# A decoder layer on one core: the down product in three row groups with the samples inside, a reordered head, and post norms that multiply by the gain first

### Which function is being tuned?

```python
def decoder_layer(x, conv_prev, h0, win_k, win_v, mem_k, mem_v, p):
    ...
    hf = rmsnorm(x, p['g_ffn_pre'])
    f = (jax.nn.silu(hf @ p['w_gate']) * (hf @ p['w_up'])) @ p['w_down']
    x = x + rmsnorm(f, p['g_ffn_post'])
    return x, conv_new, h_new, new_k, new_v

def reference(x_prompt, x_sample, ...):
    ...
    # x_prompt: 1 x 1024 rows of 1024; x_sample: 8 x 4 = 32 rows of 1024; w_gate, w_up: 1024 x 2816; w_down: 2816 x 1024
    yp, pc, ph, pk, pv = decoder_layer(yp, conv0, h00, None, None, mk, mv, p)
    ys, sc, sh, sk, sv = decoder_layer(ys, state_conv[i], state_ssm[i], cache_win_k[i], cache_win_v[i],
                                       cache_mem_k[i], cache_mem_v[i], p)
```

### What was edited?

- The down product runs in three groups of 384, 384 and 288 columns instead of two of 512; the last holds 256 prompt rows and the 32 sample rows. The separate sample matmuls go. There are 144 units instead of 96, and w_down is read and split three times instead of twice.
- Three norms follow each group: three after the first, three after the second, three at the end (before: five inside the second half, four at the end).
- A post norm multiplies by the gain once the square sum is there and then multiplies by the inverse root and adds the row in one instruction (before: both factors first, then the sum).
- In the first five pairs the order is P6, P5, P7, P4, P3 instead of P6, P7, P5, P4, P3; the forms are made in another order, and P5's output is taken after P7's.

```diff
-SEQUENCE += [(p, q) for p in range(PAIRS) for q in PRODUCTS if p >= EARLY or q not in ("P1", "P2")]
+SEQUENCE += [(p, q) for p in range(EARLY) for q in ("P6", "P5", "P7", "P4", "P3")]
+SEQUENCE += [(p, q) for p in range(EARLY, PAIRS) for q in PRODUCTS]
...
-NU = 2 * KT * 6
-POSTS = (0, 1, 2, 3, 8, 4, 5, 6, 7)
-POST_AT = {6 * KT + a: q for q, a in enumerate((2, 3, 4, 5, 8))}
+GROUP_N = (384, 384, 288)
+GROUP_A = (384, 384, 256)
+NU = 3 * KT * 6
+POSTS = tuple(range(9))
+POST_AT = {6 * KT * (g + 1) + a: 3 * g + a - 2 for g in range(2) for a in (2, 3, 4)}
...
-    3: (("post", 8), ("weight", 6), ("s2", 4), ("s4", 4)),
-    4: (("turn", 5), ("norm", 7), ("s2", 5), ("s4", 5)),
-    5: (("norm", 8), ("turn", 6), ("form", ("S2", 0)), ("s2", 6), ("s4", 6)),
-    6: (("turn", 8), ("weight", 7), ("weight", 8), ("form", ("S3", 0)), ("weight", 9)),
-    7: (("turn", 7), ("s2", 7), ("s4", 7), ("weight", 10), ("form", ("S2", 1))),
-    8: (("form", ("S3", 1)), ("weight", 11)),
-    9: (("form", ("S1", 0)), ("form", ("S1", 1)), ("weight", 12)),
-    10: (("form", ("A22", 0)), ("form", ("A22", 1))),
-    11: (("form", ("S4", 0)), ("form", ("S4", 1))),
+    3: (("post", 8), ("weight", 6)),
+    4: (("turn", 5), ("norm", 7), ("norm", 8), ("s2", 4)),
+    5: (("turn", 6), ("s2", 5), ("s4", 4), ("s4", 5), ("form", ("S2", 0)), ("s2", 6)),
+    6: (("turn", 8), ("weight", 7), ("weight", 8), ("form", ("S1", 0)), ("weight", 9), ("s4", 6)),
+    7: (("turn", 7), ("s2", 7)),
+    8: (("weight", 10), ("form", ("S2", 1)), ("s4", 7), ("form", ("S1", 1)), ("weight", 11)),
+    9: (("form", ("S3", 0)), ("form", ("S3", 1)), ("weight", 12)),
+    11: (("form", ("A22", 0)), ("form", ("A22", 1))),
+    12: (("form", ("S4", 0)), ("form", ("S4", 1))),
...
             def post(t):
                 n = t - 6
+                after(dve, "postsq", n)
+                after(dve, "x_done", n - 1)
+                dve.tensor_tensor(tmp[:], pair[place_of("post", t)][:], gain[:, 0], ALU.mult).then_inc(S["scaled_done"], 1)
+                after(dve, "scaled_done", n)
                 after(dve, "postrs", n)
-                after(dve, "x_done", n - 1)
-                dve.scalar_tensor_tensor(tmp[:], pair[place_of("post", t)][:], st["post"][:, 2:3], gain[:, 0], ALU.mult, ALU.mult)\
-                    .then_inc(S["scaled_done"], 1)
-                after(dve, "scaled_done", n)
-                dve.tensor_tensor(rows_of(t), rows_of(t), tmp[:], ALU.add).then_inc(S["x_done"], 1)
+                dve.scalar_tensor_tensor(rows_of(t), tmp[:], st["post"][:, 2:3], rows_of(t), ALU.mult, ALU.add).then_inc(S["x_done"], 1)
...
+                if p < EARLY and q == "P5":
+                    return
+                out_of(p, q)
+                if p < EARLY and q == "P7":
+                    out_of(p, "P5")
...
+                if h == 2:
+                    after(act, "as_done", PAIRS // 2 - 1)
+                    act.activation(a[:, k, 256:288], a_s[:, 2 * i:2 * i + 2], ACT.Copy).then_inc(S["as_hi_done"], 1)
...
                 for k in range(kt):
-                    a_hi, a_lo = (a[:, (k0 + k) % 4, :] for a in chunk[(k0 + k) // 4])
+                    a_hi, a_lo = (a[:, (k0 + k) % 4, 0:GROUP_N[h]] for a in chunk[(k0 + k) // 4])
                     for m, (w, a) in enumerate(((ring_hi, a_hi), (ring_hi, a_lo), (ring_lo, a_hi))):
-                        ins = pe.matmul(b[:], w[:, n % RING, k, :], a, start=(c == 0 and k == 0 and m == 0), stop=(c == 5 and k == kt - 1 and m == 2))
+                        ins = pe.matmul(b[:, 0:GROUP_N[h]], w[:, n % RING, k, :], a, start=(c == 0 and k == 0 and m == 0), stop=(c == 5 and k == kt - 1 and m == 2))
                 ins.then_inc(S["prod_done"], 1)
-
-            def sample_down(u):
-
-                h, j, c = unit_of(u)
-                k0, kt = 8 * (c // 2), 2 * UNIT_K[c]
...
-                for k in range(k0, k0 + kt):
-                    r = NS * (k % 4)
-                    ins = pe.matmul(bank[2][r:r + NS, 0:P], a_s[:, k, :], raw_d[u // 2 % 4][:, k - k0, :], start=(k < 4), stop=(k >= FT - 4),
-                                    skip_group_check=True)
-                ins.then_inc(S["dsmp_done"], 1)
```

More of the change, by code:

```diff
@@ L2583, in held_free @@
         return AT[PAIRS - 1, ("P1", "P6", "P2", "P7", "P5", "P4")[i // 2]]
-    return NG + 6 * (KT - 1) + (0, 0, 1, 1, 2, 2, 3, 3, 4, 5, 5)[i]
+    return NG + 6 * (KT * h - 1) + (0, 0, 1, 1, 2, 2, 3, 3, 4, 5, 5)[i]
 def build_ffn(nc, keep, io, F, begun, ident):
@@ L2624, in build_ffn @@
         st = {k: at("st" + k, [P, 3], GAP + 2 * D + 160 + 32 * n) for n, k in enumerate(("pre", "post"))}
-        held_at_0 = [at(f"held{n}", [P, 2, 512], OTL + 4 * D * n) for n in range(3)]
-        held_at_1 = [at(f"next{n}", [P, 2, 512], o) for n, o in enumerate((OTL, OTL + 4 * D, OTL + 8 * D, HN, TMP, R2 + 8 * D, RAW + 16 * D, 4 * D, 12 * D))]
-        held = lambda h, i: (held_at_1[i] if h else held_at_0[i % 3])[:] if i < 9 else sg[i % 2][:].rearrange("p (e h) n -> p h e n", h=2)[:, h]
+        held_at_0 = [at(f"held{n}", [P, 2, 384], OTL + 4 * D * n) for n in range(3)]
+        held_at_1 = [at(f"next{n}", [P, 2, 384], o) for n, o in enumerate((OTL, OTL + 4 * D, OTL + 8 * D, R2 + 8 * D, RAW + 16 * D, PAN + 12 * D, PAN + 28 * D,
+                                                                           PAN + 44 * D, 8 * D))]
+        in_order = lambda a: a.rearrange("p (e h) n -> p e (h n)", h=2)
+        part = lambda h: slice(384 * h, 384 * h + GROUP_A[h])
+        held = lambda h, i: (held_at_1[i] if h else held_at_0[i % 3])[:, :, 0:GROUP_A[h]] if i < 9 else in_order(sg[i % 2][:])[:, :, part(h)]
         raw_d = [at(f"raw_d{n}", [P, KT, P], o) for n, o in enumerate((R2, R2 + 4 * D, RAW, RAW + 4 * D))]
-        ot_half = [at("ot0", [P, 4, 512], 16 * D), at("ot1", [P, 4, 512], XF)]
+        ot_half = [at("ot0", [P, 4, 384], 16 * D), at("ot1", [P, 4, 384], XF)]
         ot = lambda j: ot_half[j // 4][:, j % 4]
         gain_f = at("gain_f", [P, D], XF + 8 * D)
-        ys = at("ys", [P, D], SHARED + 16 * D)
-        xrow = [at(f"xrow{n}", [P, D], OTL + 4 * D * n) for n in range(3)]
+        xrow = [at(f"xrow{n}", [P, D], o) for n, o in enumerate((SHARED + 16 * D, 12 * D, NEXT + 6 * D))]
         sq_out, scaled = at("sq_out", [P, D], HN), at("scaled", [P, D], TMP)
-        chunk = [form[n] for n in ("A11", "S2", "A12", "S3", "S1", "A22")]
+        chunk_at = ((NEXT, NEXT + 16 * D), (PAN, PAN + 6 * D), (NEXT + 10 * D, NEXT + 26 * D), (PAN + 16 * D, PAN + 22 * D), (PAN + 32 * D, PAN + 38 * D), (0, 3 * D))
+        chunk = [tuple(at(f"a{n}{e}", [P, 4 if n < 5 else 2, 384], o, F32R) for e, o in zip(("hi", "lo"), two)) for n, two in enumerate(chunk_at)]
         bank = [ctx.enter_context(nc.psum_tensor(f"f_bank{n}", [P, 512], F32)) for n in range(4)]
@@ L2652, in build_ffn @@
         fs_done s2_done s4_done fhi_done flo_done hi_done lo_done prod_done t1_done first_done t_done out_done silu1 silu3 am1 am3
-        smp_done y4_done st2_done sgs_done as_done ahi_done alo_done ot_done dsmp_done ys_done""".split()
+        smp_done y4_done st2_done sgs_done as_done ahi_done alo_done as_hi_done as_lo_done ot_done""".split()
         S = {n: sem(n) for n in names}
@@ L2697, in build_ffn @@
         next_split = {}
-        for i in range(PAIRS // 2):
-            next_split.setdefault(held_free(1, i) + 1, []).append(i)
+        for h in (1, 2):
+            for i in range(PAIRS // 2):
+                next_split.setdefault(held_free(h, i) + 1, []).append((h, i))
         def splits(s, split):
@@ L2703, in splits @@
                 split(0, i)
-            for i in next_split.get(s, ()):
-                split(1, i)
+            for h, i in next_split.get(s, ()):
+                split(h, i)
         scope = ExitStack()
@@ L2726, in load_held, with load_next @@
                 sp.wait_ge(a_stored[i % 2], 16 * (i // 2 + 1))
-                sp.dma_start(held(0, i), F["a_rows"][i].rearrange("p (e h) n -> p h e n", h=2)[:, 0]).then_inc(held_full[i % 3], 16)
-            def load_next(i):
-                if i < 3:
+                sp.dma_start(held(0, i), in_order(F["a_rows"][i])[:, :, part(0)]).then_inc(held_full[i % 3], 16)
+            def load_next(h, i):
+                if h == 2:
+                    after(sp, "alo_done", PAIRS // 2 + i)
+                elif i < 3:
                     after(sp, "alo_done", 6 + i)
[L2732 to L2735, removed]
+                elif i == 3:
+                    after(sp, "prod_done", NG - 1)
+                sp.dma_start(held(h, i), in_order(F["a_rows"][i])[:, :, part(h)]).then_inc(next_full[i], 16)
             def load_down(n):
@@ L2745, in load_down @@
                     after(sp, "lo_done", NG + 2 * (n - 4) + 1)
-                    after(sp, "dsmp_done", min(n - 4, 23))
                 w = io["w_down"][D * c:D * c + P * kt, P * j:P * j + P]
@@ L2752, in load_rows @@
                     sp.wait_ge(y_stored[q % 3], 16 * (q // 3))
-                else:
```

(85 more changed lines are left out.)

### What does the profiler show before the change?

One profiled execution on the slowest core, in us unless ns is written; L12 is line 12 of the kernel. 1 busy time (PEld: TensorE's weight loads), 2 busy tenths in 40 slices (PEclk: granted clock), 3 DMA queues, 4 the chain that ended last, 5 costly groups with the idle time before them and its releaser, 6 DMA issues. The chain is left out here.

```text
span 1699.4 us, 25258 instructions
## 1 busy us (share of the span) xinstructions
PE 1614.3 (95%) x9681; PEld 1363.4 (80%) x9681; DVE 967.2 (57%) x1365; ACT 724.3 (43%) x1410; POOL 261.2 (15%) x331
## 2 busy tenths in 40 slices
PE   7999999998989989999998899999999999999996
PEld 7988888887769989999787677777777777777785
DVE  3578879985654755334357865555555564226323
ACT  4556657665434544333356422222222243225222
POOL 2013324432201122222314100000000000001001
PEclk9999999999989999999999899999999999999998
DMA  6543333333629543453544222222222254434531
GB/s 188 131 111 85 76 112 84 91 111 130 172 77 274 146 137 115 137 154 107 174 127 172 74 75 76 87 75 75 75 75 75 75 167 158 125 122 154 165 96 72
DMA packets 260906, 200.89 MB, mean 118 GB/s; under 512 B 33956, under 2 KB 242960, under 8 KB 259363
## 3 DMA queue, kind: packets, MB, share of 16 engines
q1 hardware_dynamic: 256178, 182.50, 35.9%
q0 software_dynamic: 4608, 16.78, 2.9%
HBM read 173.94 MB, written 26.32 MB: 118 GB/s over the span
## 5 line engine op out<-in xcount | busy, mean ns | idle before, releaser
L980 PE MATMUL bank<-next_hi,panel_hi 128*128 128x384 f32 (+1 forms) x432 | 149.9, 347 | 2.1 <-DVE panel_lo L744 1.3
L3066 DVE TENSOR_TENSOR ring_lo<-f_raw_d,ring_hi 128x512 fp32r<-128x512 f32 (+1 forms) x96 | 61.5, 646 | 157.0 <-ACT ring_hi L2883 157.0
L980 PE MATMUL bank<-next_hi,panel_lo 128*128 128x384 f32 (+1 forms) x432 | 139.7, 323 | 0.0
L980 PE MATMUL bank<-next_lo,panel_hi 128*128 128x384 f32 (+1 forms) x432 | 139.6, 323 | 0.0
L2277 DVE TENSOR_TENSOR panel_lo<-panel_raw,panel_hi 128x1024 fp32r<-128x1024 f32 x62 | 80.9, 1305 | 101.4 <-ACT panel_hi L2168 101.3
L2883 ACT ACTIVATE ring_hi<-f_raw_d 128x512 fp32r<-128x512 f32 (+1 forms) x96 | 57.1, 595 | 160.1 <-PE f_bank L3281 159.2
L2830 POOL TENSOR_SCALAR f_stpost<-f_stpost 128x1 f32<-128x1 f32 x12 | 5.4, 453 | 736.3 <-ACT f_sq_out L2991 733.2
L744 DVE TENSOR_TENSOR panel_lo<-panel_raw,panel_hi 128x1024 fp32r<-128x1024 f32 x65 | 83.6, 1287 | 58.4 <-ACT panel_hi L558 58.2
L2875 ACT ACTIVATE ring_hi<-f_T 128x512 fp32r<-128x512 f32 x88 | 55.5, 630 | 122.1 <-PE f_bank L3243 117.7
L558 ACT ACTIVATE panel_hi<-panel_raw 128x1024 fp32r<-128x1024 f32 x66 | 69.8, 1058 | 68.0 <-PE bank L980 65.2
L2414 PE MATMUL b_bank<-next_hi,panel_hi 128*128 128x384 f32 x256 | 93.4, 365 | 2.3 <-ACT xm L1468 2.3
(11 more groups left out here) (603 smaller groups left out, 4473.8 us busy)
## 6 DMA issues: line engine op xcount, KB each, us to landing
panel_raw<-w_in SPq DMA_DIRECT2D x108, 256.0 KB, 3.3
f_raw_d<-w_down SPq DMA_DIRECT2D x32, 512.0 KB, 3.9
panel_raw<-w_xq SPq DMA_DIRECT2D x24, 512.0 KB, 4.0
panel_raw<-w_xo SPq DMA_DIRECT2D x24, 512.0 KB, 4.2
f_raw<-w_gate SPq DMA_DIRECT2D x11, 1024.0 KB, 5.3
f_raw<-w_up SPq DMA_DIRECT2D x11, 1024.0 KB
a_rows<-f_sg SPq DMA_DIRECT2D x11, 1024.0 KB, 3.9
cross_raw<-cache_mem_k POOLq DMA_DIRECT2D x16, 512.0 KB, 4.8
```

The lines of the kernel that those rows point to most:

```text
L980: mm_ = pe.matmul(bank[s2][:, 0:w], a[:, s2, k, :], b[:, k, 0:w], start=(k == 0 and m == 0), stop=(k == KT - 1 and m == 2))
L3066: dve.tensor_tensor(ring_lo[:, s, 0:kt], raw_d[u // 2 % 4][:, kt * (c % 2):kt * (c % 2) + kt], ring_hi[:, s, 0:kt].bitcast(F32), ALU.subtr ...
```

### How long did it take before?

| | |
|---|---|
| time, median of 3 runs | 1704.0 us (1702.47 to 1704.89) |
| the profiled execution | 1701.12 us, span 1699.4 us |
| mean granted TensorE clock | 0.985 |
| TensorE matmul busy | 1614.3 us (95%) |
| VectorE, ScalarE, GpSimd busy | 967.2, 724.3, 261.2 us |
| TensorE busy in 930-940, 940-950, 950-960, 960-970 us | 6.11, 8.69, 5.88, 9.23 us of 10 each |
| VectorE busy in the same four stretches | 7.92, 9.61, 9.27, 8.11 us |
| first and last matmul of the prompt rows' down product | 1405.9 us, about 1680.4 us |
| longest wait of a down matmul (between the halves) | 3.0 us |
| DMA in the down stage, stretches of 40 us | 53 to 168 GB/s; 130 GB/s in 1440-1480 |
| gain products of the last four norms begin at | 1684.47, 1687.45, 1690.44, 1693.70 us |

### What did the forecast say?

TensorE, busy nearly throughout, was taken to bound the down product by its matmuls' number and width, with a tail of four norms behind. Terms: -13 + 4 - 4.5 - 2 = -15.5 us; forecast 1688 us, range 1680 to 1697.

### Faster or slower?

Change in run time: -1.5%.

The changed kernel took 1677.08 us (median; 1674.28 to 1679.76) and the one before 1703.24 us in the same job: ratio 0.9849, 95% interval 0.9833 to 0.9865, 26 us faster. The forecast was 1688 us, 1680 to 1697: the right direction, but 16 us where 26 came, and outside the range.

A forecast was written before the change was run, and what follows sets the result against it.

The forecast's parts named there:

- The head: Between 930 and 970 us: P5 follows P6 without waiting for P7's form, VectorE's work stays; 2 us less.
- The down product: Down stage, paced by its matmuls' number and width: 13 us net gain, 4 back for a second change of group.
- 6 us more for the narrower columns: Down product: 528 matmuls each of 384, 384 and 288 columns take 253 us, against 247 for 1056 of 512.
- 19 less without the separate sample matmuls: Down product: 23 sample groups cost 18 us, all 24, which the change drops, 19.
- 4 more for a second change of group and what goes with it: Down product: another change like the earlier 3.0 us one, and VectorE's splits and norms in shorter units; 4 us for all.
- The tail: After the down product: one of four norms goes and the gain product's wait ends; 4.5 us less in all.
- the norm that is gone: Tail: one of four norms falls away, 3.0 us a piece.
- The gain product ahead of the inverse root: Tail norms: gain product no longer waits 0.44 us; first norm about one us shorter, the next ones a little.
- The slower way: Last down group: w_down at 130 GB/s takes 88 us, 19 more, kernel 1708 us; chance of slower 0.05.

### Why the forecast had the direction right and the head wrong

The kernel became 26 us faster, and the main cause is three gains in three stages: by the traces, 10.5 us in the head with the gate and up product, 9.0 in the down product, 5.9 in the tail. With the whole old head put back the gain fell from 26.2 to 17.2 us; with the three down groups alone it was 12.5 us.

- **The head: forecast 2 us, measured 9 to 10.5. This is the step that failed.** The forecast held that the new order lets P5 follow P6 without waiting for P7's form while VectorE's work stays, read TensorE's idle time from 930 to 970 us alone, and counted 2 us. P7's form was not what TensorE waited for: before, the last residual of S3 was done at 952.4 us and P7 began at 960.77, right behind VectorE's reading of P6. P7 adds onto the PSUM bank in which P6 lies, and VectorE needs P6 by itself first; so TensorE sat idle 4.67 us before P7 in the first pair and 0.78 in each of the next four, and each of these four took 16.70 us where it now takes 15.69. For these four pairs, 4.0 us together, the forecast had nothing. With P5 between them, VectorE reads P6 while TensorE works in another bank. This is shown from both sides: the old order in pairs 1 to 4 alone brought back 16.70 us a pair and the 0.78 us wait (1679.7 us); the same old order with P7 in a bank of its own ran at 15.69 us (1674.0 us). The Trainium skill, "PSUM — Partial Sum Buffer", section "The four PSUM rules", says that a matmul that does not open a group adds onto what an earlier one has written. No time here tests that rule; what the runs show is that the kernel makes P7 wait for the reading of P6, and that the 0.78 us vanish once P7 opens a bank of its own.
- **The first pair** gave the larger half of the head's gain, 5.8 us between the block's first transpose and the first pair's sample sum. Putting the old order back in pair 0 alone cost 1.2 to 1.8 us of it in the trace. The reordered table of head tasks is worth about 3 us: norm 8 ahead cut the wait for the last normed rows from 3.89 to 0.59 us (another wait grew from 1.52 to 2.90), and the residuals of A22, 2.36 us on VectorE, no longer stand ahead of the reading of P6. The new form of the norms gave some 0.6 to 1.0 us. The idle time before the first pair's sum fell from 10.1 to 6.1 us, and the mean granted clock from 930 to 970 us rose from 0.87 to 0.96, so the stretch gained more than the idle time itself. How those parts split is read from one trace each and is good to about half a microsecond.
- **The down product: forecast 9 us, measured 9.0, in part by luck.** Forecast were 6 us more for the narrower columns, 19 less without the separate sample matmuls, 4 more for a second change of group and what goes with it. The narrower matmuls come every 0.173 and 0.133 us, as read before from other lines of the kernel, which makes 6 us more. The sample matmuls had cost 18 us: the first half took 141.9 us where its 528 matmuls at 0.234 us take 123.6. The rest came to 3 us, and not for the reason given. The 3.0 us that the forecast charged to the change of halves lie before the matmul at 1587.52 us, 40 us behind that change, where VectorE waited for the rows of a norm and held the next weights back; and in the changed kernel no change of group costs TensorE a wait. The changed kernel has another stop in its place, 3.6 us: a piece of w_down queued behind three stores and the three row loads that wait for them, and ScalarE waited 7.07 us for it. What is left of the rest goes with the granted clock, 0.93 and 0.90 in the 40 us around that stop: in the kernel with P7 in its own bank, which has the same down product and kept 1.00, it took 262.1 us instead of 265.2 (0.5 of that by a shorter stop), and the rest came to nothing.
- **The tail: forecast 4.5 us, measured 5.9.** The groups alone took it from 19.3 to 15.0 us: 3.3 us for the norm that is gone, where the forecast counted 3.0, some 0.7 from the end of the last norm to the end of the span (the last store is that of the 32 sample rows, 128 KB instead of 512), and 0.3 from the last matmul to the first norm. The gain product ahead of the inverse root took 1.6 more, as forecast (1.5).
- **The slower way**, w_down at 130 GB/s in the last group, did not come: DMA moved 277 GB/s from 1600 to 1620 us. The last group did take 79.5 us instead of the forecast's 69. What the forecast named, w_down beside stores and rows, cost the 3.6 us above, through the order of the queue rather than through the rate; three norms' transposes (some 0.8 us each) and the clock make most of the remainder.

### What carries over to other kernels?

When a product is accumulated onto a PSUM bank whose partial sum another engine still has to read, put a product of another bank between the two, or give the second a bank of its own: here 1 us a pair, with either. Before a reordering is priced, find the engine and the instruction that end the wait: here it was not the operand that the forecast named. A wait of under a microsecond on the bottleneck engine should be looked for in every turn of a loop before a reordering is priced by its largest idle stretch. Small side products that run as separate short matmuls can be cheaper as columns of the main ones: here 32 more columns in 528 matmuls replaced 18 us of their own.

### What was not expected of the hardware?

- The code ahead of the change ends at another time in each profile: the feed-forward block began at 909.1 us before, at 913.1 and 913.5 us in the changed kernel and the one with pair 0's old order, at 909.2 to 910.4 us in the other four. In the profile of the changed kernel TensorE waits 3.7 us for the cache_mem_v transfers there, against 1.4 before. The changed kernel's four times lie in two pairs, 1679.1 and 1679.8, 1675.0 and 1674.3 us; whether each pair belongs to one such start is not shown, since only one of the four was profiled.
- A stop of some 3 us (2.8 to 3.6) comes at the same unit of the third group in all six kernels with three groups. In five of them the mean granted clock falls to 0.90 to 0.93 in a 20 us stretch with the stop or behind it; in the kernel with P7 in its own bank it stayed at 1.00, and there the down product was shortest, 262.1 us. What makes that difference is not shown.
- The 3.0 us stop of the kernel before, at 1587.52 us, has another source than those of the six: VectorE waited for a row load, and ScalarE for no transfer. The mean granted clock stayed at 1.00 after it.
